# Splitting fourteen 4 KB row buffers 4 and 10 instead of 6 and 8 between two gather rings

**Trace summary.** One profiled execution on the slowest core, in us unless ns is written; L12 is line 12 of the kernel. 1 busy time (PEld: TensorE's weight loads), 2 busy tenths in 40 slices (PEclk: granted clock), 3 DMA queues, 4 the chain that ended last, 5 costly groups with the idle time before them and its releaser, 6 DMA issues.

```text
span 4138.1 us, 35960 instructions
## 1 busy us (share of the span) xinstructions
PE 2676.8 (65%) x12100; PEld 1379.1 (33%) x12100; DVE 2443.5 (59%) x6412; ACT 421.6 (10%) x960; POOL 2300.4 (56%) x2118
## 2 busy tenths in 40 slices
PE   5656666666666666666666567666666646666666
PEld 4631234223322342233323343334233214433341
DVE  3676475646665666666665766476747564444472
ACT  1110000100011001100110011001100001111000
POOL 0157755675567656766576647755775532232426
PEclk9777888788878888887798888878888756666658
DMA  4589999999999989999899989999999953444749
GB/s 162 189 312 379 406 369 377 363 395 391 355 370 400 408 343 350 383 411 355 340 393 406 363 341 390 409 361 377 362 391 370 373 194 140 140 171 160 277 171 361
DMA packets 375916, 1366.46 MB, mean 330 GB/s; under 512 B 60978, under 2 KB 72434, under 8 KB 348082
## 3 DMA queue, kind: packets, MB, share of 16 engines
q0 software_dynamic: 304128, 1107.43, 69.2%
q1 hardware_dynamic: 71602, 256.73, 16.2%
HBM read 1357.80 MB, written 6.18 MB: 330 GB/s over the span
## 4 chain that ended last, share of the span: by engine, by line
DMA 26%; POOL 26%; PE 22%; issue 12%; DVE 12%; ACT 1%; SPq 1%; DVEq 0%; POOLq 0%; ACTq 0%
DMA v_ring<-down_rows,codesT 17%; POOL u_ring L521 13%; POOL v_ring L532 13%; PE ps L576 6%; PE ps L599 5%; DMA u_ring<-up_rows,codes 4%; DMA wbuf<-weights 4%; PE ps L755 3%; DVE arena L1173 2%; PE ps L800 2%; DVE u_ring L1206 1%; DVE root_t L1173 1%; DVE root_y L1173 1%; PE ps L812 1%; PE ps L827 1%
## 5 line engine op out<-in xcount | busy, mean ns | idle before, releaser
L1206 DVE CUSTOM_DVE_ANT_0 u_ring<-u_ring,xn 128x1024 f32<-128x1024 f32 x1056 | 1270.2, 1222 | 942.4 <-DMA u_ring<-up_rows,codes 942.2
L576 PE MATMUL ps<-v_ring,Z 128*32 128x512 f32 x4224 | 1181.8, 778 | 862.2 <-DMA v_ring<-down_rows,codesT 670.5
L521 POOL DMA_INDIRECT u_ring<-up_rows,codes x1056 | 1165.2, 1103 | 999.6 <-DVE dots L1206 434.3
L532 POOL DMA_INDIRECT v_ring<-down_rows,codesT x1056 | 1133.1, 1073 | 825.4 <-PE ps L576 477.7
L576 PEld LDWEIGHTS ps<-v_ring,Z 128*32 128x32 f32 x4224 | 192.8, 125 | 1599.5 <-DMA v_ring<-down_rows,codesT 1091.2
L599 PE MATMUL ps<-wbuf,xT 128*128 128x256 f32 (+1 forms) x2016 | 507.0, 415 | 216.3 <-DMA wbuf<-weights 141.5
L599 PEld LDWEIGHTS ps<-wbuf,xT 128*128 128x128 f32 (+1 forms) x2016 | 396.3, 203 | 350.4 <-issue 153.8
L755 PE MATMUL ps<-xT,wbuf 128*128 128x128 f32 (+1 forms) x2304 | 329.5, 304 | 24.9 <-DMA wbuf<-weights 24.0
L755 PEld LDWEIGHTS ps<-xT,wbuf 128*128 128x128 f32 x2304 | 311.0, 218 | 102.9 <-issue 75.1
L1030 ACT ACTIVATE arena<-arena,nb 128x128 f32<-128x128 f32 (+7 forms) x64 | 49.6, 775 | 497.9 <-DVE nb L1177 497.9
L712 PE MATMUL ps<-kT,qT 96*128 96x512 f32 (+3 forms) x192 | 90.8, 587 | 7.3 <-DVE nb L1177 5.7
(11 more groups left out here) (260 smaller groups left out, 2299.7 us busy)
## 6 DMA issues: line engine op xcount, KB each, us to landing
wbuf<-weights SPq DMA_DIRECT2D x216, 1024.0 KB, 8.4
u_ring<-up_rows,codes POOLq DMA_INDIRECT x1056, 8.7
v_ring<-down_rows,codesT POOLq DMA_INDIRECT x1056, 8.5
table<-ffn_w SPq DMA_DIRECT2D x9, 512.0 KB, 7.1
resid<-x_prompt SPq DMA_DIRECT2D x8, 512.0 KB, 6.8
table<-decay_in SPq DMA_DIRECT2D x8, 512.0 KB, 10.0
y_prompt<-arena SPq DMA_DIRECT2D x8, 512.0 KB
kT<-cache_latent SPq DMA_DIRECT2D x64, 64.0 KB
```

The lines of the kernel that those rows point to most:

```text
L521: pool.indirect_dma_start(out=u_ring[:, i % U_RING, :], out_offset=None, in_=up_rows, in_offset=bass.IndirectOffsetOnAxis(ap=codes[:, of, ...
L532: pool.indirect_dma_start(out=v_ring[:, v % V_RING, :], out_offset=None, in_=down_rows, in_offset=bass.IndirectOffsetOnAxis(ap=codesT[:, t ...
L576: mm = pe.matmul(acc[32 * c:32 * c + 32, half, :], Z[:, g % 2, at:at + GS], v_ring[:, v % V_RING, half * 512:(half + 1) * 512], start=Fals ...
L1206: dve.tensor_tensor_reduce(u, u, xn[:, 1 if t == TILES else t % 2], 1.0, 0.0, ALU.mult, ALU.add, dots[:, k:k + 1]).then_inc(dot_done, 1)
```

**Starting point.**

| what | value |
|---|---|
| time, median of 3 (lowest to highest) | 4135.44 us (4133.43 to 4138.31) |
| time of the profiled execution | 4139.87 us |
| its span in the profile | 4138.1 us |
| busy TensorE / VectorE / GpSimd / ScalarE | 2676.8 / 2443.5 / 2300.4 / 421.6 us |
| moved by DMA | 1366.46 MB, 330 GB/s over the span |
| share of the DMA queues for the gathers | 69.2% of 16 engines' span |
| share of the weights' queue | 16.2% |

**Task.**

```python
q = (xb @ w_peer_q).reshape(n, PEER_HEADS, 2, PEER_QDIM // 2)
s1 = jnp.einsum('nhd,kd->nhk', q[:, :, 0], sub_keys1)
s2 = jnp.einsum('nhd,kd->nhk', q[:, :, 1], sub_keys2)
...  # top 16 of each, top 16 of the 256 sums -> experts, vs
g = jax.nn.softmax(vs, axis=-1)
act = jax.nn.gelu(jnp.einsum('nd,nhkd->nhk', xb, peer_u[experts]), approximate=False)
return jnp.einsum('nhk,nhkd->nd', g * act, peer_v[experts])
```

**Modification.** Two buffers of 4 KB per partition move from the U ring to the V ring. No instruction is added or taken away; the two constants size the buffers, their semaphores and the distance at which each gather waits.

```diff
-U_RING, V_RING = 6, 8
+U_RING, V_RING = 4, 10
```

**After the run.** Change in run time: +2.7%.

The changed kernel takes 4245.87 us (median of 8 runs, 4230.94 to 4256.43) against 4132.30 us (8 runs beside it): a ratio of 1.0272, with a 95% interval of 1.0256 to 1.0288, or 114 us more. Each engine runs as many instructions as before, and the bytes moved are the same 1366.46 MB.

The account below looks back on a forecast made before the run. The prediction took the kernel to be bound by its transfers from about 300 to 3240 us. It added +50 us for the prompt and +25 us for the ninth tile, together about +70 us: 4205 us, range 4110 to 4330.

Parts of the forecast that it names:

- the missing 3% of DMA share: Prompt, 300 to 3240 us: DMA engines 97% busy at 378 GB/s, bytes unchanged, so at most some 90 us to win.
- U's stalls hold V back too: Prompt: the issue order is fixed, so each U stall also delays V gathers and the extra V buffers seldom fill.
- A U buffer's turn: Prompt: at shortest 11 us; six buffers allow 20 us, four only 13, leaving 2 us for VectorE to be late.
- The sum for the prompt: Prompt: 250 us more U stalls, perhaps 150 us of V stalls regained, about half the remaining 100 us hidden: +50 us.
- the hidden half: Prompt: the DMA queues hide about half of the 100 us of stalls left after U's loss and V's gain.
- The sum for the ninth tile: Ninth tile: with four rows ready VectorE ends about 5 us later at each of ten places, partly hidden: +25 us.
- partly hidden: Ninth tile: part of the 5 us delay at each of ten places costs no time, leaving +25 us.
- The way to the other side: Whole kernel: V is the real limit, ten buffers feed DMA, shorter landings let four U buffers suffice; 40 us won, about 4095 us.

**Why the prediction was right, and where its sum was short.**

The main cause is shown: four U buffers are too few. With the U ring alone cut from six to four (V left at eight) the kernel took 4256.66 us, the whole of the changed kernel's loss (4245.87 us against 4132.30).

- **The prompt is bound by its transfers, so that only the missing 3% of DMA share, some 90 us, could be won.** Nothing was won, so the bound itself was not tested. The reading under it is weaker than it looked: from 300 to 3240 us the DMA share was 0.97 at 377 GB/s before, 0.96 at 370 after, and 0.96 at 363 with six U and six V buffers, where the kernel took 4333.65 us. A share this near to full did not tell these kernels apart; the rate did.
- **U's stalls hold V back too, so the extra V buffers seldom fill.** This held. In the prompt the stalls on V buffers fell from 277 to 25 us, but against the kernel with four U and eight V buffers this bought at most the 11 us between the medians.
- **A U buffer's turn (landing, dot product, issue) takes 11 us and four buffers allow 13, so VectorE may be 2 us late and is often later.** The direction held, the measure was poor: it gives no size for the loss. (It also takes the 420 us of a stretch for a tile; from one copy of the latents, which comes once a tile, to the next the seven gathering tiles took 430 us each, which changes little.) At one place of a prompt tile GpSimd stood 15.2 us instead of 6.1 before VectorE came back, and then VectorE's sixth to eighth row waited 2.84, 2.10 and 1.31 us, though that tile as a whole lost only 2 us. With five U and nine V buffers the kernel took 4143.78 us, no different from before: with the rings changed together the loss comes as a step, not in proportion. The places of the prompt take mostly three to five rows, so this fits a ring as large as what VectorE wants at once; which of the two, burst or turn, makes the step in the prompt was not separated.
- **The sum for the prompt, +50 us, was short: it measured 75 us.** It assumed 250 us more of stalls (GpSimd waiting for a free buffer) on U and 150 us less on V, and that the DMA queues hide about half of the 100 us left. Over the prompt's work, U stalls rose by 384 us (287.8 to 672.3) and V stalls fell by 252 us, a net of 133 us, of which 75 us came through and some 44% cost no time. So the hidden half was about right, and the mis-sized term is the stalls, on U above all. How stalls become time is not shown tile by tile: 30 of the 75 us were lost by the third tile's start, and the cause of that is open.
- **The sum for the ninth tile, +25 us, was short as well: 49 us.** It put VectorE 5 us later at each of ten places, 50 us, and called that partly hidden. The mechanism was right: after four ready rows the next three were waited for, 1.69, 2.69 and 2.66 us in one sequence, and the step from sequence to sequence grew from 54.4 to 60.1 us. The wait was sized well, too: VectorE waited 46 us longer for U rows in this tile (121.4 to 167.7). The error is "partly hidden": the tile took 49 us longer, about as much as that wait grew. With four rows at these places instead of seven, the steps were 47.9 us with rings of 6 and 8 and 48.1 us with 4 and 10, and the ninth tile's loss shrank from 49 to 10 us. (The forecast's two terms add up to 75 us; it wrote about 70.)
- **The way to the other side** (four U buffers suffice because landings get shorter) had a true half: the median landing of a U gather fell from 8.7 to 7.2 us. It was not enough: at the place of the prompt tile above the next U gather went out only after 15.2 us of standing still, and a shorter landing doesn't help a gather that isn't issued.

The Trainium skill, in "DMA: Bandwidth & Descriptors", section "Anatomy of one DMA", puts a DMA issued by GpSimd at about 2.0 us plus its bytes at 436 GB/s; an estimate from it for the 512 KB of a gather is 3.2 us, with which a buffer's turn would be some 5.4 us, well inside the 13 us that four buffers allow on average. The traces don't agree: the shortest U landing is 5.0 us before and 4.9 us after, the medians 8.7 and 7.2 us.

**What to carry to other kernels.**

Size a ring by the consumer's largest bite and not by the mean rate alone: with bites of four rows instead of seven the same four buffers cost the ninth tile 10 us instead of 49. What the length of the consumer's absence adds was not separated from this.

Where one engine issues two streams in a fixed order, read its stalls by ring and add them up. In the five splits run here at the same places the sum told which would lose: 912 us (six U and eight V buffers) and 965 us (five and nine) went with 4132 and 4144 us, 1118 us (four and eight) and 1125 us (four and ten) with 4257 and 4246 us, and 1205 us (six and six) with 4334 us. None of the other four made the sum of the first fall.

A place that takes more rows than the ring holds can be cut smaller without any memory: with four U and ten V buffers, four rows a place for seven brought the kernel from 4245.87 to 4188.95 us. With the old rings the same cut gave 4113.77 us, a ratio of 0.9955; there the sequence looked at had no wait for rows, so that gain has another cause, which was not looked into.

**What the runs showed that had not been expected.**

- Two buffers fewer for V (six and six) cost 200 us, 1.6 times the 123 us that two fewer cost U, and the landings of both streams fell to a median of 6.4 us. The shorter landing came with a lower rate (363 GB/s for 377 from 300 to 3240 us), so it was no sign of faster transfers.
- TensorE's busy time rose from 2676.8 to 2748.6 us for the same instructions, with a mean granted clock of 0.780 for 0.789. In the ninth tile it was 566.9 us at 0.68 before and 592.7 us at 0.66 after. How much of that lies on the path was not separated; in one sequence of the ninth tile VectorE's three waits for rows make 7.0 of the 7.4 us by which its step is longer (3644.17 to 3704.00 us after, 3560.43 to 3612.89 us before).
